# A two-layer hybrid mixer: the input projection runs on the unscaled layer input, and each finished tile is multiplied by the reciprocal rms afterwards

**Profiler page.** One profiled execution on the slowest core, in us unless ns is written; L12 is line 12 of the kernel. 1 busy time (PEld: TensorE's weight loads), 2 busy tenths in 40 slices (PEclk: granted clock), 3 DMA queues, 4 the chain that ended last, 5 costly groups with the idle time before them and its releaser, 6 DMA issues.

```text
span 3309.6 us, 55543 instructions
## 1 busy us (share of the span) xinstructions
PE 2831.3 (86%) x21122; PEld 2695.1 (81%) x21122; DVE 1342.6 (41%) x2586; ACT 954.6 (29%) x1731; POOL 1093.5 (33%) x829
## 2 busy tenths in 40 slices
PE   4989878788978779999978997887889686998996
PEld 3989867777967779899978996877689576998996
DVE  4059345432333344333332781663032434431433
ACT  3212222212232243233332222221122323432431
POOL 2414312453321233244432342234333123232442
PEclk9979977899988779999987898898899788899998
DMA  3424421444431342333333344224536116232332
GB/s 140 118 59 113 157 62 51 135 144 145 137 128 51 90 139 68 101 93 92 92 104 92 85 116 138 58 74 146 172 93 204 47 52 175 62 98 87 90 91 87
DMA packets 179772, 346.25 MB, mean 105 GB/s; under 512 B 20928, under 2 KB 38096, under 8 KB 175104
## 3 DMA queue, kind: packets, MB, share of 16 engines
q1 hardware_dynamic: 155456, 285.44, 30.3%
q10 hardware_dynamic: 17856, 33.02, 2.7%
q0 software_dynamic: 6272, 25.17, 2.3%
HBM read 294.42 MB, written 49.14 MB: 104 GB/s over the span
## 4 chain that ended last, share of the span: by engine, by line
PE 75%; DVE 11%; ACT 4%; DMA 4%; issue 2%; SPq 2%; POOL 1%; DVEq 1%; ACTq 0%; POOLq 0%
PE gp L1014 59%; PE gp L1379 2%; DVE xl L1428 2%; PE pC L1221 2%; DMA raw<-in_w_in 1%; PE pC L1301 1%; PE pC L1323 1%; PE pC L1269 1%; DVE on L1452 1%; POOL sl L655 1%; PE pD L1094 1%; PE pA L1099 1%; PE pD L1096 1%; DVE sl L2006 1%; DMA m<-in_s_m 1%
## 5 line engine op out<-in xcount | busy, mean ns | idle before, releaser
L646 POOL TENSOR_TENSOR wl<-raw,wh 128x512 fp32r<-128x512 f32 x752 | 1023.9, 1366 | 2043.3 <-ACT wh L710 1999.0
L1014 PE MATMUL gp<-xh,wh 128*128 128x260 f32 x6016 | 1265.5, 293 | 123.6 <-POOL wl L646 66.0
L1014 PE MATMUL gp<-xl,wh 128*128 128x260 f32 x6016 | 1241.3, 289 | 0.0
L1014 PE MATMUL gp<-xh,wl 128*128 128x260 f32 x6016 | 1239.8, 289 | 0.0
L1014 PEld LDWEIGHTS gp<-xh,wh 128*128 128x128 f32 x6016 | 966.9, 196 | 136.6 <-issue 97.8
L1014 PEld LDWEIGHTS gp<-xl,wh 128*128 128x128 f32 x6016 | 960.8, 195 | 0.0
L1014 PEld LDWEIGHTS gp<-xh,wl 128*128 128x128 f32 x6016 | 957.6, 194 | 0.0
L710 ACT ACTIVATE wh<-raw 128x512 fp32r<-128x512 f32 x752 | 470.3, 631 | 1535.8 <-PE gp L1014 1447.9
L2035 DVE TENSOR_TENSOR ub<-ub,sl 128x520 f32<-128x520 f32 x32 | 32.5, 1014 | 223.8 <-ACT ub L990 223.8
L1813 DVE MAX8 sl<-sl 40x8 f32<-40x1025 f32 x64 | 78.2, 1221 | 19.6 <-DMA sl<-tmp_scores 8.4
L1815 DVE FIND_INDEX8 sl<-sl 40x8 uint32<-40x1025 f32 x64 | 77.5, 1211 | 0.0
(11 more groups left out here) (404 smaller groups left out, 2661.6 us busy)
## 6 DMA issues: line engine op xcount, KB each, us to landing
raw<-in_w_in SPq DMA_DIRECT2D x496, 256.0 KB, 3.1
raw<-in_w_out SPq DMA_DIRECT2D x128, 256.0 KB, 3.0
raw<-in_w_gate SPq DMA_DIRECT2D x128, 256.0 KB, 3.0
out_u<-ub ACTq DMA_DIRECT2D x124, 260.0 KB, 2.1
sl<-out_u SPq DMA_DIRECT2D x28, 1040.0 KB, 11.2
sl<-tmp_usr SPq DMA_DIRECT2D x24, 256.0 KB, 7.4
h<-in_x SPq DMA_DIRECT2D x4, 1040.0 KB, 8.0
tmp_mix<-sl SPq DMA_DIRECT2D x4, 1040.0 KB, 5.1
```

Source lines behind the costliest of these rows:

```text
L646: pool.tensor_tensor(wl[s][:, :, :], raw[s][:, :, :], wh[s][:, :, :].bitcast(F32), ALU.subtract)\
L1014: last = pe.matmul(gp[q][:, j, 0:HALF], w[s][:, k, :], x[:, k0 + k, j, :], start=(start and k == 0 and w is wh and x is xh), stop=(stop an ...
```

**Timings so far.**

| what | value |
|---|---|
| time, median of 3 runs | 3315.58 us (3312.27 to 3321.07) |
| span of the profiled execution | 3309.6 us |
| TensorE matmul busy | 2831.3 us, 86% |
| VectorE busy | 1342.6 us, 41% |
| GpSimd busy | 1093.5 us, 33% |
| ScalarE busy | 954.6 us, 29% |
| chain that ended last | PE 75%, DVE 11%, ACT 4%, DMA 4%, issue 2%, others 4% |

**Task.**

```python
def rmsnorm(x, g):
    xf = x.astype(jnp.float32)
    y = xf * lax.rsqrt(jnp.mean(xf * xf, axis=-1, keepdims=True) + EPS)
    return (y * g.astype(jnp.float32)).astype(x.dtype)

def mixer_layer(h, pl, lw, pos, attend, st):
    c = split_cols(rmsnorm(h, g_norm) @ w_in)
    ...        # c['a_*']: sparse attention, c['r_*']: retention, c['m_*']: mLSTM, c['g_*']: gated linear attention
    mixed = jnp.concatenate([a_out * silu(c['a_z']), r_out * silu(c['r_z']),
                             m_out * silu(c['m_z']), g_out * silu(c['g_z'])], axis=-1)
    h = h + mixed @ w_out
    h = h + jax.nn.sigmoid(h @ ple_gw) * (pl @ ple_w)
    return h, (a_k, a_v, c['a_ik'], ret_s, m_c, m_n, m_m, conv_buf, gla_s)
```

**Change tried.** The split at a layer's start takes `h` times the norm weight, without the reciprocal rms. ScalarE makes `xh` by a copy with a scale from the norm weights, and VectorE makes `xl` by one instruction that multiplies and subtracts. In layer 1 this is done quarter by quarter while the last gate tile of layer 0 runs. In layer 0 the parameters are loaded first, the loads of `x` and of the first weight tile alternate, and each quarter of `x` is split as it lands; the squares come after it, into `sl`, and VectorE adds them up in wide instructions. The sum of squares goes through TensorE after the second input tile, into `pA` and `pB` instead of `gp`; the reciprocal rms stands in a buffer of its own, `rr`. `store_u` becomes two parts: ScalarE copies a tile out (`copy_u`), GpSimd multiplies `ut` and `ub` by `rr` (`scale_u`), and ScalarE then waits for this and issues the store (`send_u`). The order around the fourth cut of a weight tile changes with it. TensorE waits for the multiplied tiles ahead of the transposes of `ut` (`rows`).

```diff
+        def u_scaled(eng, L, tiles):
+            for q in range(2):
+                eng.wait_ge(scaled[q], L * (TI // 2) + (tiles + 1 - q) // 2)
...
         def _(sp):
-            sp.dma_start(con[:, :], ins["con"]).then_inc(s_in, 16)
-            for g in range(4):
-                sp.dma_start(h[:, 4 * g:4 * g + 4], ins["x"][:, 4 * g:4 * g + 4]).then_inc(x_landed[g], 16)
-            sp.dma_start(pg[:, 0:1], ins["pages_col"]).then_inc(s_in, 16)
+            sp.dma_start(par[:, :], ins["par"][0]).then_inc(s_par, 16)
...
-            for t in range(2):
-                w_in_tile(0, t)
+            for g in range(4):
+                sp.dma_start(h[:, 4 * g:4 * g + 4], ins["x"][:, 4 * g:4 * g + 4]).then_inc(x_landed[g], 16)
+                weights(g, 0, ins["w_in"][0, :, KQ * g:KQ * g + KQ])
+            sp.dma_start(con[:, :], ins["con"]).then_inc(s_in, 16)
+            sp.dma_start(pg[:, 0:1], ins["pages_col"]).then_inc(s_in, 16)
+            w_in_tile(0, 1)
             for L in range(DEPTH):
-                if L:
-                    sp.wait_ge(dve_done, dve_at.at(L - 1, "h_gated"))
-                sp.dma_start(par[:, :], ins["par"][L]).then_inc(s_par, 16)
                 with sp.Fori(2, FREE_TILES + 2) as t:
                     w_in_tile(L, t)
...
+                if L < DEPTH - 1:
+                    sp.dma_start(par[:, :], ins["par"][L + 1]).then_inc(s_par, 16)
...
+            def scale_u(L, q, p, tile):
+                pool.wait_ge(emptied[q], p + (L * EMPTIED + 2))
+                where = bass.ds(tile, 1) if not isinstance(tile, int) else slice(tile, tile + 1)
+                pool.tensor_tensor(ut[:, where], ut[:, where], rr[:, :, TH:HALF].unsqueeze(1), ALU.mult)
+                pool.tensor_tensor(ub[q][:, :, :], ub[q][:, :, :], rr[:, :, :], ALU.mult).then_inc(scaled[q], 1)
             def serve(L):
-                return lambda p, o, within_in: cut_low(o % NQ, p * 2 + (L * USES + o // NQ))
+                def quarter(p, o, within_in):
+                    if o % NQ == NQ - 1 and (within_in or 2 * NQ * p + o == IN_ITEMS + NQ - 1):
+                        scale_u(L, (o // NQ + 1) % 2, p - 1 + o // NQ, p * 2 + (o // NQ - 1))
+                    cut_low(o % NQ, p * 2 + (L * USES + o // NQ))
+                return quarter
...
             for L in range(DEPTH):
-                pool.wait_ge(dve_done, dve_at.at(L, f"in.low{NQ - 1}"))
+                for t in (1, 2):
+                    for s in range(NQ):
+                        cut_low(s, t + L * USES)
+                pool.wait_ge(dve_done, dve_at.at(L, "rr"))
+                for t in range(2):
+                    scale_u(L, t, 0, t)
                 for x in range(2):
                     gather_kidx(L, x)
-                with pool.Fori(1, FREE_TILES + 1) as t:
-                    for s in range(NQ):
-                        cut_low(s, t + L * USES)
+                with pool.Fori(1, FREE_TILES // 2) as p:
+                    for q in range(2):
+                        for s in range(NQ):
+                            cut_low(s, p * 2 + (L * USES + q + 1))
+                        scale_u(L, q, p, p * 2 + q)
                 cuts.begin(L)
...
-            def store_u(L, q, p, tile):
+            def copy_u(L, q, p, tile):
                 act.wait_ge(consumed[NQ - 1], tile + (L * USES + 2))
                 act.wait_ge(stored[q], p * 16 + (16 * L * (TI // 2) + 16))
                 act.activation(ub[q][:, :, :], gp[q][:, :, 0:HALF], ACT.Copy)
                 where = bass.ds(tile, 1) if not isinstance(tile, int) else slice(tile, tile + 1)
                 act.activation(ut[:, where], gp[q][:, :, TH:HALF].unsqueeze(1), ACT.Copy).then_inc(emptied[q], 1)
-                act.wait_ge(emptied[q], p + (L * EMPTIED + 2))
+            def send_u(L, q, p, tile):
+                act.wait_ge(scaled[q], p + (L * (TI // 2) + 1))
                 act.dma_start(u[tile + L * TI], ub[q][:, :, :].rearrange("p j t -> p (j t)")).then_inc(stored[q], 16)
             def serve(L):
                 def quarter(p, o, within_in):
+                    finished = (L, (o // NQ + 1) % 2, p - 1 + o // NQ, p * 2 + (o // NQ - 1))
+                    ends = o % NQ == NQ - 1 and (within_in or 2 * NQ * p + o == IN_ITEMS + NQ - 1)
+                    if ends:
+                        copy_u(*finished)
                     cut_high(o % NQ, p * 2 + (L * USES + o // NQ))
-                    if o % NQ == NQ - 1 and (within_in or 2 * NQ * p + o == IN_ITEMS + NQ - 1):
-                        store_u(L, (o // NQ + 1) % 2, p - 1 + o // NQ, p * 2 + (o // NQ - 1))
+                    if ends:
+                        send_u(*finished)
                 return quarter
...
+            def high_in(L, k):
+                act.activation(xh[:, k], h[:, k], ACT.Copy, scale=pr("norm", k, k + 1)).then_inc(act_done, act_at.step(f"in.high{k}"))
+            def rms(done, at, step):
+                for j, bank in enumerate((pA, pB)):
+                    last = act.activation(rr[:, j], bank[:, 0:HALF], ACT.Sqrt, bias=eps[:, :], scale=1.0 / D)
+                last.then_inc(done, at.step(step))
...
-            act.wait_ge(s_in, 32)
+            act.wait_ge(s_par, 16)
             act.wait_ge(eps_set, 1)
-            for s in range(NQ):
-                cut_high(s, 0)
+            for g in range(4):
+                act.wait_ge(x_landed[g], 16)
+                for k in range(4 * g, 4 * g + 4):
+                    high_in(0, k)
+                cut_high(g, 0)
             for k in range(KB):
-                if k % 4 == 0:
-                    act.wait_ge(x_landed[k // 4], 16)
-                if k >= 2:
-                    act.wait_ge(dve_done_last, dve_last.at(0, f"summed{k - 2}"))
-                act.activation(ub[k % 2][:, :, :], h[:, k], ACT.Square).then_inc(act_done_last, act_last.step(f"square{k}"))
+                last = act.activation(sl[:, k], h[:, k], ACT.Square)
+                if k % 8 == 7:
+                    last.then_inc(act_done_last, act_last.step(f"squares{k // 8}"))
+                    if k == 7:
+                        for s in range(NQ):
+                            cut_high(s, 1)
             for L in range(DEPTH):
+                if L:
+                    for s in range(NQ):
+                        cut_high(s, L * USES + 1)
+                copy_u(L, 0, 0, 0)
+                for s in range(NQ):
+                    cut_high(s, L * USES + 2)
+                copy_u(L, 1, 0, 1)
                 act.wait_ge(pe_done, pe_at.at(L, "sumsq"))
-                act.activation(ub[0][:, :, :], gp[0][:, :, 0:HALF], ACT.Sqrt, bias=eps[:, :], scale=1.0 / D).then_inc(act_done, act_at.step("rms"))
-                for k in range(KB):
-                    act.wait_ge(dve_done, dve_at.at(L, f"scaled{k}"))
-                    high(L, "in", k, sl[:, k])
-                with act.Fori(0, FREE_TILES // 2) as p:
+                rms(act_done, act_at, "rms")
+                for q in range(2):
+                    send_u(L, q, 0, q)
+                with act.Fori(1, FREE_TILES // 2) as p:
                     for q in range(2):
                         for s in range(NQ):
                             cut_high(s, p * 2 + (L * USES + q + 1))
-                        store_u(L, q, p, p * 2 + q)
+                        copy_u(L, q, p, p * 2 + q)
...
-                def gates(p, cuts=2):
+                def sigmoid(p, q):
+                    act.wait_ge(consumed[NQ - 1], p * 2 + (L * USES + GATE_USE + q + 2))
+                    act.wait_ge(emptied[q], p + (L * EMPTIED + EMPTIED - TO // 2 + 1))
+                    act.activation(ub[q][:, :, :], gp[q][:, :, 0:HALF], ACT.Sigmoid).then_inc(sig_done[q], 1)
+                def gates(p, q):
+                    for s in range(NQ):
+                        cut_high(s, p * 2 + (L * USES + GATE_USE + q + 1))
+                    sigmoid(p, q)
+                with act.Fori(0, TO // 2 - 1) as p:
                     for q in range(2):
-                        tile = p * 2 + (L * USES + GATE_USE + q)
-                        if q < cuts:
-                            for s in range(NQ):
-                                cut_high(s, tile + 1)
-                        act.wait_ge(consumed[NQ - 1], tile + 2)
-                        act.wait_ge(emptied[q], p + (L * EMPTIED + EMPTIED - TO // 2 + 1))
-                        act.activation(ub[q][:, :, :], gp[q][:, :, 0:HALF], ACT.Sigmoid).then_inc(sig_done[q], 1)
-                last = L == DEPTH - 1
-                with act.Fori(0, TO // 2 - last) as p:
-                    gates(p)
-                if last:
-                    gates(TO // 2 - 1, 1)
+                        gates(p, q)
+                end = TO // 2 - 1
+                gates(end, 0)
+                if L == DEPTH - 1:
+                    sigmoid(end, 1)
+                else:
+                    act.wait_ge(s_par, 16 * (L + 2))
+                    for s in range(NQ):
+                        if s == NQ - 1:
```

(134 more changed lines are left out.)

**Outcome.** The kernel now needs 0.63% less time.

The changed kernel takes 3293.32 us (3284.98 to 3303.80, 4 runs) beside 3317.05 us before (3312.27 to 3321.07, 4 runs). The ratio is 0.9937 with a 95% interval of 0.9919 to 0.9956: faster by 0.6%, about 21 us. This document goes by the measured ratios with their intervals; they are not the quotients of the medians (here 0.9928) and can differ from them by 0.1%. The profiled executions span 3309.6 us before and 3283.1 us after.

A forecast was written before the change was run, and what follows sets the result against it. TensorE's projection matmuls were taken to set the pace over most of the span, except at both layer starts. Sum: 3315.6 - 35 - 22 + 14 = 3272 to 3273 us; predicted 3272 us, range 3254 to 3295.

The forecast's parts named there:

- the starts: At both layer starts TensorE would wait less: about 35 us gained in layer 0 and about 22 us in layer 1.
- the giveback: Time lost again to GpSimd's 124 multiplications, where it meets the chain: put at 14 us.
- the start of layer 0: Third tile starts near 42 us instead of near 77, behind the last squares and their sum: about 35 us gained.
- The start of layer 1: Second input tile starts near 1667 us instead of 1691.65; a microsecond or two goes back: about 22 us gained.
- ScalarE standing still until GpSimd has multiplied the tile: At each tile end ScalarE starts its next step in the stages 1 to 2 us later; part of the 14 us.
- late cuts and stretched instructions of VectorE: TensorE already waits 66 us for GpSimd's cuts, and VectorE's instructions stretch beside GpSimd's; part of the 14 us.
- The part that the prediction led with: TensorE's wait for GpSimd's weight cuts, already 66 us before the change; part of the 14 us given back.
- GpSimd's 205 us of new work: 124 multiplications of 128x520 on GpSimd, forecast at about 170 us busy, most of it in its idle 2043 us.

**Why the prediction was half right: the starts came as forecast, the giveback was two and a half times its price.**

The prediction took 35 us for the start of layer 0 and 22 us for that of layer 1, gave back 14 us, and named 3272 us. The kernel takes 3293.32 us beside 3317.05 us (ratio 0.9937, 0.9919 to 0.9956), just inside the range up to 3295 us but with about half of the forecast gain.

**The start of layer 0: right.** Splitting x as it lands puts the first matmul of the third tile 35.7 us earlier, against a forecast of 35. The third tile starts at 42.60 us, against a forecast of 42.

**The start of layer 1: right in its mechanism, two microseconds too large.** It gives 20.1 us at the third tile, not 22. The forecast had the input quarters ready as TensorE frees the old ones, and so the second tile some 11.4 us behind the end of the last gate tile. It started 15.0 us behind it (1640.1 and 1655.1 us). VectorE's multiply-and-subtract, 16 times between 1634 and 1651 us, took 0.75 us twelve times and 1.77 to 1.79 us four times, each time beside GpSimd's cut of the next weights; an instruction of the same kind and size took 0.75 us at the same place in the trace before. The fourth quarter is ready at 1650.86 us, 10.7 us after the end of the last gate tile, and TensorE waits 1.95 us for it. Another 1.2 us are TensorE's clock, which fell during that quarter: it took 4.19 us, against 2.98 us in the one kernel of this family where the clock stayed up. The Trainium skill, page "SBUF — State Buffer", section "SBUF: two separate sides", says that VectorE and GpSimd share a pair of ports that one instruction holds until its end, so the other is blocked. This trace agrees in kind: besides the four long ones above, a product of two 128x520 operands on VectorE takes 0.70 us alone and 1.33 us or more when GpSimd's cut runs.

**The two starts together: right.** The kernel with the new starts and nothing else of the change took 0.9834 of before (0.9817 to 0.9852), 55 us less, against 57 forecast.

**The giveback: the step that failed.** The prediction named the right mechanism, ScalarE standing still until GpSimd has multiplied the tile, and priced it together with late cuts and stretched instructions of VectorE at 14 us "where it meets the chain". Measured, it is 34 to 47 us. The change took 0.9937 of before, the kernel with the starts alone 0.9834 (34 us), and the kernel with both multiplications left out and everything else kept 0.9827 (36 us); with the stores on SyncE, putting ScalarE's wait back cost 1.4% (47 us). The intervals of the last two differences overlap.

What was mis-sized: the wait was taken as 1 to 2 us a tile. Its median is 1.2 us, but it grows to 4 us and more where GpSimd has cuts queued ahead of the multiplication, and to 15 us where it has gathers, and the 124 waits sum to 269.5 us, where the kernel before had 9.1 us. Too little of it was put on the chain: in the profiled executions TensorE is idle for 453.5 us in the changed kernel and for 430.6 us in the one without the multiplications, 23 us more where the sum had 14. Behind 40 of the 124 stores ScalarE's next instruction is a step of a stage's own chain (an exponential, a root, a copy out of PSUM), and TensorE waits for these steps or for VectorE's behind them. The part that the prediction led with, TensorE's wait for late weight cuts, hardly moved: 81.6 us with the wait and the multiplications, 85.1 us without the multiplications. And the sum had no term for TensorE's clock, in which the rest of the loss lies.

**The main cause, shown.** The loss is ScalarE's in-order wait for GpSimd, and neither GpSimd's work nor the issue of the store. With the stores moved to SyncE, so that ScalarE never waits, and all multiplications still on GpSimd, the kernel took 3239.99 us, 0.9797 of before. With that wait alone put back on ScalarE, without the issue, it took 0.9938 of its before (0.9925 to 0.9952), as the change does, and TensorE was idle for 455.0 us instead of 430.9 us. With the stores on SyncE and the multiplications left out it took 0.9812 (0.9800 to 0.9825), no faster than with them (0.9780 to 0.9813). GpSimd's 205 us of new work (124 times 1359 and 299 ns) fit into its idle time, as the prediction expected of most of it.

**The order around the cuts.** The prediction said nothing of it. With the old order (cut first, multiply after) the kernel took 0.9982 of before (0.9965 to 0.9998), 0.45% more than the change. The new order, multiplication ahead of the fourth cut, shortens the very wait that costs the time: ScalarE's stand before the stores is 269.5 us in all with it and 399.1 us without.

**What stayed open: the clock's part.** The wait costs more than the idle time that it adds. With the stores on SyncE, between the profiled executions with ScalarE's wait put back and without it, the span falls by 52.9 us (3283.2 to 3230.3), while TensorE's busy time falls by 28.8 us (2828.2 to 2799.4) at the same 21,122 matmuls. That is the granted clock, 0.892 and 0.905. In the six and five timed runs it was 0.885 to 0.892 with the wait and 0.900 to 0.905 without it. These two kernels ran on different chips; on the chip of the first, the kernel without the multiplications had 0.896 to 0.900.

The stretch that differs most is a part of the attention stage of layer 0. First the kernel with the wait, then without it, then the kernel before, over nearly the same instructions (us, busy of PE, PEld, DVE, ACT, POOL, then the granted clock):

```profile
440.00:588.00 148.00, 122.28 (x798) 111.21 (x798) 81.22 (x176) 38.88 (x86) 46.85 (x42) 0.82 0.22 63
```

```profile
432.00:565.00 133.00, 109.95 (x791) 101.61 (x790) 81.57 (x174) 38.92 (x86) 46.37 (x42) 0.92 0.24 69
```

```profile
467.00:611.00 144.00, 119.90 (x794) 108.90 (x794) 80.56 (x175) 38.97 (x86) 36.32 (x28) 0.83 0.23 65
```

In the first two VectorE, ScalarE and GpSimd are busy for the same time within 0.5 us, and TensorE needs 12.3 us more for its matmuls with the wait and is idle 2.7 us longer. But the kernel before, which has no such wait, had the low clock here too. The eight profiled executions, with the last column over the same 836 matmuls of this stretch in each (about 440 to 604 us):

| kernel | ScalarE waits for the multiplication | TensorE idle, us | TensorE busy, us | clock, whole span | clock, this stretch |
|---|---|---|---|---|---|
| before | no | 478.3 | 2831.3 | 0.892 | 0.80 |
| changed | yes | 453.5 | 2829.6 | 0.893 | 0.78 |
| changed, old order around the cuts | yes | 469.9 | 2815.8 | 0.895 | 0.89 |
| stores on SyncE, wait put back | yes | 455.0 | 2828.2 | 0.892 | 0.79 |
| starts only | no | 434.2 | 2828.4 | 0.891 | 0.80 |
| multiplications left out | no | 430.6 | 2820.4 | 0.895 | 0.81 |
| stores on SyncE | no | 430.9 | 2799.4 | 0.905 | 0.90 |
| stores on SyncE, multiplications left out | no | 427.8 | 2814.6 | 0.900 | 0.87 |

The idle time sorts the changed kernels by the wait: 453 to 470 us with it, 428 to 434 us without. The clock of this stretch doesn't: 0.78, 0.79 and 0.89 with the wait, 0.80 to 0.90 without. The Trainium skill, page "TensorE: Matmul & The Clock Gate", section "What's actually happening", says that the clock follows how busy TensorE has been recently. Over the whole span the timed runs of the changed kernels lean that way (0.882 to 0.895 with the wait, 0.891 to 0.905 without), but the kernel before, with the most idle time, had 0.889 to 0.897, in its runs on both chips. So the idle time that the wait adds is shown, and why the clock falls in one kernel and not in another is not.

**What to carry to other kernels.**

When work is moved to an idle engine, don't price only its busy time (here 205 us, which cost nothing by themselves): ask which in-order engine now waits for its signal, what stands in that engine's program behind the wait, and what stands in the helper's queue ahead of the work. A store that must wait for a helper belongs with an engine that loses nothing by waiting, here SyncE, which turned a gain of 0.6% into one of 2.0%. Put the work that others wait for ahead of the work that has slack (the multiplication ahead of the fourth cut was worth 0.45%).

**What the runs showed of the hardware.**

- The granted clock differs between kernels with the same matmuls: 0.885 to 0.892 in the kernel with the stores on SyncE and ScalarE's wait, 0.900 to 0.905 in the one without the wait, and this made up 28.8 us of 52.9 us between the profiled executions. Over the same 836 matmuls of one stage it was 0.78 to 0.81 in five kernels and 0.87 to 0.90 in three, and ScalarE's wait doesn't sort them.
- The clock fell right behind a short idle time, but not each time. TensorE's timeline in the changed kernel, at the fourth quarter of layer 1's first tile (start, length of two overlapping matmuls, idle time before):

```profile
1650.90 0.51 PE L1079 MATMUL gp<-xh,wh 128*128 128x260 f32 x2 [1.95 <-DVE xl L1494]
...
1652.50 0.64 PE L1079 MATMUL gp<-xh,wh 128*128 128x260 f32 x2
...
1666.22 0.40 PE L1079 MATMUL gp<-xh,wh 128*128 128x260 f32 x2
```

  After the idle 1.95 us the pairs ran at the fast level (2.4 GHz, 0.40 us in the last row) for 1.6 us, and then, though TensorE was busy again, at the slow one (1.2 GHz, 0.64 us) until 1655.9 us. The granted clock (the column behind the busy times) says the same:

```profile
1652.50:1655.90 3.40, 3.40 (x18) 3.40 (x17) 2.06 (x7) 0.50 (x1) 1.19 (x1) 0.52 0.52 152
1656.00:1666.00 10.00, 10.00 (x86) 10.00 (x85) 0.00 (x0) 2.48 (x6) 4.79 (x4) 1.00 0.29 86
```

  All seven kernels with the new starts are idle there for 1.92 to 1.96 us. In six of them the quarter behind it takes 4.17 to 4.30 us. In the seventh (stores on SyncE) it takes 2.98 us, so the idle time alone doesn't decide it.

- GpSimd's multiplication of 128x520 takes 1.30 us (median; the mean is 1.36 us), ScalarE's copy of the same size 0.60 us, and VectorE's multiplication 0.70 us alone.
- VectorE's multiply-and-subtract of 128x520 takes 0.75 us, and 1.77 to 1.80 us where it meets GpSimd's cut.
